# PEER / RWKV-7 step on one core: the order of the projections and of the elementwise work in the recurrence's preparation

### What does this kernel compute?

```python
m = cs @ w_ada[i] + b_ada[i]                       # conditioning: shifts, scales, gates
xr, xw, xk, xv, xa, xg = [h + xx * mix[i] for i in range(6)]
r = xr @ wr
wlog = -jax.nn.softplus(-(w0 + jnp.tanh(xw @ w1) @ w2)) - 0.5
k = xk @ wk
v = xv @ wv
a = jax.nn.sigmoid(a0 + (xa @ a1) @ a2)
g = jax.nn.sigmoid(xg @ g1) @ g2
kk = heads(k * k_k)
kk = kk * lax.rsqrt(jnp.maximum(jnp.sum(kk * kk, axis=-1, keepdims=True), 1e-24))
k = k * (1 + (a - 1) * k_a)
decay = jnp.exp(-jnp.exp(heads(wlog)))
y, S = wkv_scan(r_h, decay, k_h, v_h, -kk, kk * a_h, s0)
...
bonus = jnp.sum(r_h * k_h * r_k, axis=-1, keepdims=True) * v_h
```

### Which lines change?

The small projections come first and their weights with them, then k, the first half of v, the key norm, the second half of v, four conditioning tiles (`ad10`), r, two conditioning tiles (`ad11`) and the bonus sum. The six mixed inputs are made in the order w, a, g, k, v, r, into XI0, XI1, BON, VF and again XI0, XI1. VectorE's scans, differences of decay sums, key scaling, reciprocal of the norm and products stand between the waits for single chunks of a projection; the factor `DECAY` goes into the scale of the exponentials. ScalarE makes all five exponentials in one place, after the second half of v and before `ad10`. The products with r are made chunk by chunk as r arrives, and the bonus product comes after `s_wkv`. ScalarE's copies of the `ad9` rows move between the root of the norm and the writing of h.

```diff
              "ad4": [(0, 10), (0, 11)], "ad5": [(1, 0)], "ad6": [(1, 1)], "ad7": [(1, 2)], "ad8": [(1, 3)],
-             "ad9": [(1, 4), (1, 5)], "ad10": [(1, 6)], "ad11": [(1, 7)], "ad12": [(1, j) for j in range(8, 12)]}
+             "ad9": [(1, 4), (1, 5)], "ad10": [(1, j) for j in range(6, 10)], "ad11": [(1, 10), (1, 11)]}
...
 STAGES += [("qa0", 4), ("se0", 1), ("qb0", 12), ("sc0", 9), ("res0", DC)]
-STAGES += [("nrm2", 1)] + ada_stage("ad9") + [("rp", DC), ("kp", DC), ("vp", DC), ("lm", 3), ("l2", 24)]
-STAGES += ada_stage("ad10") + [("kn", DC)] + ada_stage("ad11") + [("bn", DC)] + ada_stage("ad12")
+STAGES += [("nrm2", 1)] + ada_stage("ad9") + [("lm", 3), ("l2", 24), ("kp", DC), ("vp", 4), ("kn", DC), ("vq", 4)]
+STAGES += ada_stage("ad10") + [("rp", DC)] + ada_stage("ad11") + [("bn", DC)]
 NM_STEPS, NM_STEPS_S, NM_CUT = 21, 7, 13
...
         SAVM = (carve(rest + 4 * D, [NSEQ, P]), carve(rest + 6 * D, [NSEQ, P]))
-        L1 = W[:, 0].rearrange("p c m -> p (c m)")[:, 0:2048].rearrange("p (c m) -> p c m", c=DC)
-        L2 = W[:, 1].rearrange("p c m -> p (c m)")[:, 0:3072].rearrange("p (c m) -> p c m", c=3)
-        LM = W[:, 1].rearrange("p c m -> p (c m)")[:, 3072:3072 + 3 * TOK].rearrange("p (c m) -> p c m", c=3)
+        L1 = W[:, 2].rearrange("p c m -> p (c m)")[:, 0:2048].rearrange("p (c m) -> p c m", c=DC)
+        L2 = W[:, 3].rearrange("p c m -> p (c m)")[:, 0:3072].rearrange("p (c m) -> p c m", c=3)
+        LM = W[:, 3].rearrange("p c m -> p (c m)")[:, 3072:3072 + 3 * TOK].rearrange("p (c m) -> p c m", c=3)
         MASKS = sb("MASKS", [8, P])
...
         ada_tiles("ad9")
-        for name in ("wr", "wk", "wv"):
-            WT[name] = len(tiles)
-            weight_tiles(a["rwkv_" + name], GROUP[name[1] + "p"], 4)
         WT["l1"] = len(tiles)
         tiles.append(([(lambda _: L1, a["lora_in"].rearrange("p (c m) -> p c m", c=DC))], GROUP["lm"] + 2))
         WT["l2"] = len(tiles)
         tiles.append(([(lambda _: L2, a["lora_out"].rearrange("p (c m) -> p c m", c=3))], GROUP["l2"] + 23))
-        assert WT["q0"] % WRING == 0 and WT["wr"] % WRING == 2 and WT["l1"] % WRING == 0 and WT["l2"] % WRING == 1
-        for name in ("ad10", "ad11", "ad12"):
-            ada_tiles(name)
+        assert WT["q0"] % WRING == 0 and WT["l1"] % WRING == 2 and WT["l2"] % WRING == 3
+        WT["wk"] = len(tiles)
+        weight_tiles(a["rwkv_wk"], GROUP["kp"], 4)
+        WT["wv"] = len(tiles)
+        weight_tiles(a["rwkv_wv"][0:1], GROUP["vp"], 4)
+        weight_tiles(a["rwkv_wv"][1:2], GROUP["vq"], 4)
+        ada_tiles("ad10")
+        WT["wr"] = len(tiles)
+        weight_tiles(a["rwkv_wr"], GROUP["rp"], 4)
+        ada_tiles("ad11")
         WT["wo"] = len(tiles)
...
                 pe.wait_ge(s_const, 2)
-                for i, (stage, wt) in enumerate((("rp", "wr"), ("kp", "wk"), ("vp", "wv"))):
-                    if i > 0:
-                        pe.wait_ge(s_xi, i + 1)
-                    project(stage, wt, DC, (XI0, XI1)[i % 2], mixed=(i == 0))
-
                 load_wait(WT["l1"])
                 at0 = 0
                 for i, n in enumerate((LW_, LA_, LG_)):
-                    pe.wait_ge(s_xi, 4 + i)
+                    if i > 0:
+                        pe.wait_ge(s_xi, i)
                     o = group("lm", i)
                     for k in range(DC):
-                        m = pe.matmul(o[0:n, 0:TOK], L1[:, k, at0:at0 + n], (XI1, XI0)[i % 2][:, k, :],
+                        if i == 0:
+                            pe.wait_ge(s_x0, k + 1)
+                        m = pe.matmul(o[0:n, 0:TOK], L1[:, k, at0:at0 + n], (XI0, XI1, BON)[i][:, k, :],
                                       start=(k == 0), stop=(k == DC - 1))
...
                         done(pe.matmul(o[:, 0:TOK], L2[0:n, i, c * P:(c + 1) * P], LM[0:n, i, :], start=True, stop=True))
-                ada("ad10")
+                pe.wait_ge(s_xi, 3)
+                project("kp", "wk", DC, VF)
+                pe.wait_ge(s_xi, 4)
+                project("vp", "wv", 4, XI0)
                 pe.wait_ge(s_kksq, 1)
                 for c in range(DC):
                     o = group("kn", c)
-                    done(pe.matmul(o[:, 0:TOK], BLK, XI1[:, c, :], start=True, stop=True))
+                    done(pe.matmul(o[:, 0:TOK], BLK, RF[:, c, :], start=True, stop=True))
+                project("vq", "wv", 4, XI0, 4)
+                ada("ad10")
+                pe.wait_ge(s_xi, 5)
+                project("rp", "wr", DC, XI1)
                 ada("ad11")
                 pe.wait_ge(s_rk, 1)
                 for c in range(DC):
                     o = group("bn", c)
-                    done(pe.matmul(o[:, 0:TOK], BLK, XI1[:, c, :], start=True, stop=True))
-                ada("ad12")
+                    done(pe.matmul(o[:, 0:TOK], BLK, BON[:, c, :], start=True, stop=True))
                 def turn_y(tile):
...
             def rwkv():
-                for stage, dst in (("rp", RF), ("kp", KF), ("vp", VF)):
-                    for c in range(DC):
-                        copy(stage, c, dst[:, c, :], lambda o: o[:, 0:TOK])
-                    if stage == "rp":
-                        act.wait_ge(s_sh, 1)
-                        act.dma_start(out["shift"], SHIFT).then_inc(s_shr, 16)
                 copy("lm", 0, LM[0:LW_, 0, :], lambda o: o[0:LW_, 0:TOK], ACT.Tanh)
...
                     copy("l2", 2 * DC + c, GF[:, c, :], lambda o: o[:, 0:TOK])
-                for j in range(3):
-                    taken("l2", 20 + j)
-                taken("l2", 23)
-                act.sem_inc(s_sg, 1)
+                act.wait_ge(s_sh, 1)
+                act.dma_start(out["shift"], SHIFT).then_inc(s_shr, 16)
+                for c in range(DC):
+                    copy("kp", c, KF[:, c, :], lambda o: o[:, 0:TOK])
                 act.wait_ge(s_kk, 1)
-                act.activation(XI1, AF, ACT.Square).then_inc(s_kksq, 1)
+                act.activation(RF, AF, ACT.Square).then_inc(s_kksq, 1)
+                for c in range(4):
+                    copy("vp", c, VF[:, c, :], lambda o: o[:, 0:TOK])
+                act.wait_ge(s_kkn, 1)
+                act.activation(RF, RF, ACT.Sqrt).then_inc(s_kkr, 1)
+                for c in range(4):
+                    copy("vq", c, VF[:, 4 + c, :], lambda o: o[:, 0:TOK])
+
+                act.wait_ge(s_dc, 1)
+                act.activation(XX, BON, ACT.Exp, scale=-DECAY).then_inc(s_ex, 1)
+                act.activation(LW, LW, ACT.Exp, scale=DECAY).then_inc(s_ex, 1)
+                act.activation(XI0, BON, ACT.Exp, scale=DECAY).then_inc(s_ex, 1)
+                act.activation(FE[:], FE[:], ACT.Exp, scale=DECAY).then_inc(s_ex, 1)
+                act.activation(EC[:], EC[:], ACT.Exp, scale=DECAY).then_inc(s_ex, 1)
                 ada("ad10")
-                act.wait_ge(s_kkn, 1)
-                act.activation(XI0, XI0, ACT.Sqrt).then_inc(s_kkr, 1)
+                act.wait_ge(s_kkd, 1)
+                for c in range(DC):
+                    copy("rp", c, RF[:, c, :], lambda o: o[:, 0:TOK])
                 ada("ad11")
-                def exps():
-                    act.wait_ge(s_dc, 1)
-                    act.activation(XI1, XI0, ACT.Exp).then_inc(s_ex, 1)
-                    act.activation(FE[:], FE[:], ACT.Exp).then_inc(s_ex, 1)
-                    act.activation(EC[:], EC[:], ACT.Exp).then_inc(s_ex, 1)
-
-                def exps_minus():
-                    act.wait_ge(s_exu, 1)
-                    act.activation(XI1, XI0, ACT.Exp, scale=-1.0).then_inc(s_ex, 1)
-                    act.wait_ge(s_exu, 2)
-                    act.activation(LW, LW, ACT.Exp).then_inc(s_ex, 1)
-
-                ada("ad12", {0: exps, 1: exps_minus})
                 def gn_root(tile):
...
             squares(2)
-            root_and_h(2)
-            ada("ad9")
+
+            def ad9_rows():
+                copy("ad9", 0, ADR[0])
+                copy("ad9", 1, ADR[1])
+
+            root_and_h(2, ad9_rows)
+            ada_columns("ad9", 0)
+            ada_columns("ad9", 1)
             rwkv()
...
-                def mix(i, which, c):
-                    return V.do(v.scalar_tensor_tensor((XI0, XI1)[i % 2][:, c, :], XX[:, c, :], col("rwkv_mix", 8 * which + c),
+                def mix(dst, which, c):
+                    return V.do(v.scalar_tensor_tensor(dst[:, c, :], XX[:, c, :], col("rwkv_mix", 8 * which + c),
                                                        H[:, c, :], ALU.mult, ALU.add))
...
                     V.sync()
-                    mix(0, 0, c)
+                    mix(XI0, 1, c)
                     V.sync()
                     v.sem_inc(s_x0, 1)
-                v.sem_inc(s_xi, 1)
+                for dst, which in ((XI1, 4), (BON, 5), (VF, 2)):
+                    for c in range(DC):
+                        mix(dst, which, c)
+                    V.sync()
+                    v.sem_inc(s_xi, 1)
                 v.wait_ge(s_crow, 16)
```

(124 more changed lines are left out.)

### Where does the old version spend its time?

One profiled execution on the slowest core, in us unless ns is written; L12 is line 12 of the kernel. 1 busy time (PEld: TensorE's weight loads), 2 busy tenths in 40 slices (PEclk: granted clock), 3 DMA queues, 4 the chain that ended last, 5 costly groups with the idle time before them and its releaser, 6 DMA issues.

```text
span 2319.7 us, 25971 instructions
## 1 busy us (share of the span) xinstructions
PE 1617.8 (70%) x9952; PEld 738.9 (32%) x9952; DVE 1325.5 (57%) x3282; ACT 297.2 (13%) x605; POOL 1104.7 (48%) x1218
## 2 busy tenths in 40 slices
PE   6998956665655655578967997895555666555666
PEld 3666721010100101026745996573111011010112
DVE  1032677667666666433166456557766666666643
ACT  3111110100101000011133221112010010100001
POOL 2000557777777777630000000045777777777772
PEclk9999977768777677799988997897777767778768
DMA  9664699999999999963331003459999999999995
GB/s 404 239 243 174 245 388 404 404 409 409 409 409 409 406 400 410 411 245 146 118 145 38 3 3 119 163 212 345 391 409 409 409 409 408 404 408 409 393 409 220
DMA packets 176379, 718.64 MB, mean 310 GB/s; under 512 B 19712, under 2 KB 20224, under 8 KB 169344
## 3 DMA queue, kind: packets, MB, share of 16 engines
q0 software_dynamic: 165888, 604.05, 66.0%
q1 hardware_dynamic: 8208, 106.78, 11.7%
q10 hardware_dynamic: 2160, 6.14, 0.7%
HBM read 712.99 MB, written 3.91 MB: 309 GB/s over the span
## 4 chain that ended last, share of the span: by engine, by line
DMA 33%; PE 32%; POOL 15%; DVE 11%; issue 7%; ACT 1%; DVEq 0%; POOLq 0%; SPq 0%; ACTq 0%
DMA ARENA<-in_peer_u,CURU 18%; PE ps L557 16%; POOL ARENA L1854 15%; DMA ARENA<-in_peer_v,CURV 13%; PE ps L651 4%; DVE ARENA L1434 3%; PE ps L807 3%; PE ps L836 1%; PE ps L516 1%; PE ps L526 1%; DMA W<-in_w_ada 1%; PE ps L844 1%; DVE ARENA L1577 1%; PE ps L542 1%; PE ps L731 1%
## 5 line engine op out<-in xcount | busy, mean ns | idle before, releaser
L651 PE MATMUL ps<-ARENA,ST 128*32 128x512 f32 x2304 | 847.7, 899 | 501.1 <-DMA ARENA<-in_peer_v,CURV 412.1
L1434 DVE SCALAR_TENSOR_TENSOR ARENA<-ARENA,ps 128x1024 f32<-128x1024 f32 x576 | 700.7, 1220 | 423.6 <-DMA ARENA<-in_peer_u,CURU 413.9
L1854 POOL DMA_INDIRECT ARENA<-in_peer_u,CURU x576 | 544.3, 945 | 578.2 <-DVE GX L1385 401.3
L1854 POOL DMA_INDIRECT ARENA<-in_peer_v,CURV x576 | 540.3, 938 | 255.1 <-issue 151.0
L651 PEld LDWEIGHTS ps<-ARENA,ST 128*32 128x32 f32 x2304 | 130.7, 135 | 1137.4 <-DMA ARENA<-in_peer_v,CURV 871.6
L557 PE MATMUL ps<-H,W 128*128 128x288 f32 x1024 | 261.4, 418 | 2.8 <-DVEq L1745 2.8
L557 PEld LDWEIGHTS ps<-H,W 128*128 128x128 f32 x1024 | 199.2, 196 | 61.5 <-issue 3.2
L1894 POOL MEMSET W<- 128x4128 f32 x1 | 3.5, 3537 | 348.7 <-PE ps L807 348.7
L1054 ACT ACTIVATE GX<-GX 128x16 f32<-128x16 f32 x36 | 7.8, 215 | 1090.2 <-DVE GX L1385 1090.1
L557 PE MATMUL ps<-ARENA,W 128*128 128x288 f32 x512 | 127.3, 412 | 0.0
L557 PEld LDWEIGHTS ps<-ARENA,W 128*128 128x128 f32 x512 | 98.8, 193 | 27.6
(11 more groups left out here) (250 smaller groups left out, 1474.0 us busy)
## 6 DMA issues: line engine op xcount, KB each, us to landing
W<-in_w_ada SPq DMA_DIRECT2D x24, 2048.0 KB, 11.2
W<-in_peer_wq SPq DMA_DIRECT2D x8, 2048.0 KB, 8.2
W<-in_conv_w_in SPq DMA_DIRECT2D x6, 2048.0 KB, 14.3
ARENA<-in_peer_u,CURU POOLq DMA_INDIRECT x576, 8.9
ARENA<-in_peer_v,CURV POOLq DMA_INDIRECT x576, 8.9
W<-in_conv_w_out SPq DMA_DIRECT2D x2, 2048.0 KB, 9.9
W<-in_rwkv_wr SPq DMA_DIRECT2D x2, 2048.0 KB, 14.7
W<-in_rwkv_wk SPq DMA_DIRECT2D x2, 2048.0 KB, 10.0
```

The source lines that it names most:

```text
L651: m = pe.matmul(ps[QUAD * j:QUAD * (j + 1), ACC_BANK + i, :], ST[:, k, :], RVV[:, v_slot(k), i * 512:(i + 1) * 512], start=(lu % 8 == 0 an ...
L1434: v.scalar_tensor_tensor(RU[:, k % RING, :], RU[:, k % RING, :], 1.0, HROW, ALU.mult, ALU.mult, accum_out=ZB[:, u % 2, k:k + 1]).then_inc( ...
L1854: pool.indirect_dma_start(ring[:, slot, :], None, tab, bass.IndirectOffsetOnAxis(ap=idx, axis=0)).then_inc(landed[slot], 16)
```

### How long did it take before?

| what | value |
|---|---|
| median of 3 timed runs | 2316.21 us (2313.36 to 2319.8) |
| profiled execution: time, and its span | no time of its own in the record beside the three runs (the longest, 2319.8 us, is the nearest); span 2319.7 us |
| granted TensorE clock, mean over the span | 0.812 of full speed |
| TensorE (matmul) busy | 1617.8 us, 70% |
| VectorE busy | 1325.5 us, 57% |
| ScalarE busy | 297.2 us, 13% |
| GpSimd busy | 1104.7 us, 48% |
| DMA, mean rate | 310 GB/s |

### Faster or slower?

The kernel now needs 1.8% less time.

The changed kernel takes 2277.98 us (median; 2277.79 to 2280.28 us), the kernel before, timed beside it, 2318.01 us (2313.36 to 2320.95 us): a ratio of 0.9823, 95% interval 0.9809 to 0.9837, or 40.0 us less. The profiled execution took 2280.28 us, its span is 2278.5 us, 41.2 us shorter than the profiled span of before.

What follows compares the result with a forecast made beforehand. The prediction took TensorE, then VectorE, to bound the norm-to-recurrence stretch, and mostly TensorE after the change: 119.8 + 31 + 12 = 163 us against 192.6 us. Taking 28 us off, it forecast 2288 us, range 2275 to 2302 us.

Steps and rivals of the forecast that it cites:

- The main cause: Between layer 1's norm and the recurrence: TensorE, then VectorE limits; the change puts VectorE's 61 us beside k, v and r.
- The sum of the stretch: From first projection to recurrence: 119.8 + 31 + 12 = 163 us against 192.6 us, so 29 to 30 us less.
- The first small projections: TensorE's early small projections, 12 us of the 119.8 us of projections, plus 6 us waiting behind the chunkwise first mix.
- waiting for mixed inputs: Small projections need four mixed inputs early, each 4.1 us on VectorE against 4 us of matmuls; 6 us of waiting.
- The projections k, v and r: TensorE's large projections, carried over at 95.82 us within the 119.8 us that stays on the path.
- Conditioning, norm and bonus sums: TensorE's six conditioning tiles, norm and bonus sums: about 31 us, between 36 us measured and 26 us at full clock.
- the stages of expert gathers only move and keep their length: Expert stages outside the stretch: they only move, so no gain or loss was counted for them.
- The wait for the exponentials: ScalarE makes all exponentials after v, before conditioning copies; TensorE, two row products ahead, waits some 6 us.
- The forecast's way to a slower kernel: At r: late weights make TensorE run at about half clock, 32 us becoming 64 us, the time about 2320 us.
- its 29.6 us: Saving in the stretch, 163 us against 192.6 us, told as 29 to 30 us; 28 us was taken.

### Why was the prediction right in its mechanism, and short in size?

The forecast was 2288 us, with a range of 2275 to 2302 us: 28 us less than before. The kernel takes 2277.98 us, 40.0 us less (41.2 us between the profiled spans), near the lower end of the range.

- **The main cause holds: VectorE's chain was the limit between the norm and the recurrence, and now stands beside TensorE's projections.** With 14.7 us of reciprocals added to the kernel before, that stretch grew by 14.8 us; with the same added to the changed kernel it grew by 0.2 us. With the change kept and only VectorE's scans, decay sums, gates and keys held back until half of v was done, the kernel took 2304.14 us, 26.2 us more, and the stretch was 22.3 us longer. The stretch went from 204.6 to 169.6 us, which is 35.0 of the 41.2 us: TensorE's idle time in it fell from 42.0 to 13.0 us. The 12.7 us beyond the 22.3 us were not taken apart by a run.
- **The sum of the stretch was 5.4 us too long.** From the norm's reciprocal it had 12.0 us to the first projection, as before, and 163 us from there to the recurrence, 175 us; measured are 169.6 us. The first small projections, 12 us with 6 us of waiting for mixed inputs, would by this sum end 30 us after the norm; they end 29.9 us after it, but by other parts, so that the agreement is partly luck: they start 3.8 us sooner and take 21.8 us instead of 18. (They need three mixed inputs; the prediction counted four.) What was mis-sized is TensorE. The projections k, v and r were carried over at 95.8 us and take 46.56 + 15.53 + 31.14 = 93.2 us (before, TensorE's clock was granted at 0.97 in that part; now it is 1.00). Conditioning, norm and bonus sums were put at 31 us with 6 us of waiting, 37 us, and take 3.9 + 21.1 + 5.4 + 4.0 = 34.4 us, 5.2 us of them waiting.
- **One step failed: that the stages of expert gathers only move and keep their length.** Before, 4.19 MB of r's weights were loaded during the last gathers of the first expert stage; after, 2.62 MB of the small projections' weights are. The norm's reciprocal came at 1042.8 and 1043.4 us in the two traces with the old loads, and at 1038.6 to 1040.8 us in the four with the new ones, about 3.6 us earlier. With 4.19 MB more loaded at that place the changed kernel took 9.75 us more, and the norm came 6.3 us later: 1.5 to 2.3 us per MB, so 1.57 MB less are worth 2 to 4 us. The prediction left the bytes out of its sum.
- **The rest, 2.7 us from the first turning of the recurrence's operands to the end, is not the change's by these runs.** That part is 1072.3 us in the trace of before, 1068.7 us with the reciprocals added to it, and 1069.2 to 1071.4 us in the five traces of the changed kernel and its variants. The prediction also rounded its 29.6 us down to 28.
- **The wait for the exponentials, forecast at 6 us, is there.** TensorE stands for 5.2 us ahead of the first conditioning columns, which wait for ScalarE's copy behind five exponentials. One cost ahead of them is ScalarE's load of another function table, 1.28 us, between the last copy of v and the first exponential. The Trainium skill, "ScalarE activation tables: per-element evaluation and per-set limits", section "What a function is on this engine", says that two functions in different sets are one ACT_TABLE_LOAD of 1283 ns apart, and the trace agrees.
- **The forecast's way to a slower kernel did not come.** It was that r's weights come late and r takes 64 us instead of 32 us at half the clock. They were asked for at 1149.1 us, and r ran from 1168.2 us in 31.1 us without a wait, at the full granted clock.
- **What looks like a gain and is none: the earlier copies of the `ad9` rows.** The first projection starts 8.2 us after the norm instead of 12.0 us. But with the copies put back, so that it starts 11.9 us after the norm, the kernel took 2276.81 us, no more than with them moved. The first small projections wait for VectorE's mixed inputs, which come at the same time in either case to 0.1 us.

The Trainium skill, "Perfetto Trace Analysis", section "Optimization Strategies", advises, where the matmul engine is idle waiting for other engines, to optimize those that block the critical path. The trace bears this out here: between the norm and the recurrence TensorE was idle for 42.0 us before and 13.0 us after, with VectorE's work moved and not made smaller (busy for 94.4 and 95.3 us).

### What carries over to other kernels?

Where a chain of waits runs through one engine and then through another, look for what the second could have started on earlier, and order the first engine's work so that those inputs come first; what is left is at least the time that the first engine alone needs, plus the waits that the new order brings. To see whether an engine is on the path, lengthen one of its instructions by a known amount, before and after: whether the time grows by all of it or by nothing says it in two runs. When weights change places in a load queue, count what bytes move into or out of a stage that the DMA limits.

### What did the runs show of the hardware?

- The same TensorE work differs by some us with the granted clock after a wait. Behind the 22.4 us wait for the held-back keys the key norm's sixteen instructions took 6.43 us at a granted clock of 0.64; without that wait they take 3.88 us at 1.00. In the changed kernel, behind the 5.2 us wait for the exponentials, eight conditioning columns took 1.85 us at 0.50 (1.2 GHz), and eight more some 10 us later 1.06 us at 1.00 (2.4 GHz). The 0.59 and 0.77 of longer stretches there are means over both levels.
- A reciprocal on VectorE over 128x2304 float32 takes 14.55 us, a product of the same size 2.56 us; over half the size it takes 7.36 us. The one over 128x2304 was a fifth of the 68 us that ended the stretch before the change.
